# Attention with probabilities as the stationary operand, one exponential for two key tiles, and the next head's projections placed between score steps

### Which function is being tuned?

```python
q = rms_norm(q, q_gain); k = rms_norm(k, k_gain)          # head dim 128, 8 heads
k_mean = mean(k over each block of 256 keys)               # 8 blocks
gate = q . k_mean, only for blocks wholly in the past
sel_idx = top_k(gate, 3)                                   # 3 past blocks per query
s = q . k * 128**-0.5 - slope[head] * (t - key)            # in selected blocks and the own block
probs = softmax(s)                                         # causal inside the own block
o = (probs @ v) over heads, then o @ w_o, added to the residual stream
```

### What was edited?

The diff does the following, in D alone apart from constants.

- The scores of two key tiles (one block of 256 keys) go to one bank of the accumulators, and one exponential reads both. The slope term that differs between the two tiles moves into the second score matmul, whose stationary operand `esl` is now built per head.
- The probabilities become the stationary operand, 128 queries at a time, and the values the moving one, 128 columns and a column of ones, so that one matmul gives both the values' sum and the denominator. The result has queries on the partitions; it is divided on VectorE, transposed on TensorE and copied.
- The projections of head h+1 are a generator, and `tick` takes 19 pieces of it between the 36 score steps of head h. Buffers for q, k, v and the masks are doubled, and banks are given out by purpose: three for scores, two for projections, two for sums, one for the rest. Scores run two steps ahead.
- Copies of k, q and the mask move from ScalarE to VectorE, and the causal mask from GpSimd to VectorE. Without the logarithm and exponential of the denominators, ScalarE has one exponential per step.
- The weights of the output projection are loaded before the last head's attention, in place of the normalised input, and no longer before the first head.

The core of it, without the removed lines:

```diff
+    id9 = np.zeros((128, 9))
+    id9[np.arange(8), np.arange(8)] = 1.0
+    pk.add('id9', id9)
+    colv = np.zeros((128, 8, 2))
+    for h in range(8):
+        colv[32 + h, h, :] = 1.0
+        colv[64, h, 1] = 128.0 * slopes[h]
+    pk.add('colv', colv.reshape(128, 16))
...
+def make_rh0():
+    slopes = np.array([2.0 ** (-(i + 1)) for i in range(8)])
+    rh0 = np.zeros((72, S_LEN), dtype=np.float32)
+    rh0[32:40] = -slopes[:, None] * (np.arange(S_LEN) % 256)[None, :]
+    rh0[64] = 1.0
+    return rh0
...
+                pt_ = sb("pt", [128, NPT, 2, 256], BF16, pc)
+                rec = sb("rec", [128, 2, 2], F32, pc)
+                aot = sb("aot", [128, 2, 2, 128], BF16, pc)
...
+                for b in range(2):
+                    S.dma('pool', rh[0:72, b, :], rh0_d)
+                    S.memset('dve', vh[:, b, :, HD:VW], 1.0)
+                S.ts('dve', qgs[:], P('q_gain'), SCALE, ALU.mult)
+                load_head(1)
+                MISC = PS[7]
+                a_rr, s_rr, p_rr, o_rr = [0], [0], [0], [0]
+                def bank(rr, lst):
+                    rr[0] += 1
+                    return PS[lst[(rr[0] - 1) % len(lst)]]
+                def proj(hh, first=False):
                     b = hh % 2
+                        S.op('dve', lambda e, par=par: e.tensor_scalar(
+                            out=esl[0:72, b, par], in0=cst[0:72, CO['id9']:CO['id9'] + 9].unsqueeze(2).to_broadcast([72, 9, 128]),
+                            scalar1=cst[0:72, CO['colv'] + hh * 2 + par:CO['colv'] + hh * 2 + par + 1], scalar2=None,
+                            op0=ALU.add),
+                            ins=[cst[0:72, CO['id9']:CO['id9'] + 9], cst[0:72, CO['colv']:CO['colv'] + 16]],
+                            outs=[esl[0:72, b, par]])
...
+                    def A(n):
+                        for t1 in (n, n + 1) if first and n in (0, 2) else ():
+                            rms_tile(t1, 'g_mix', 1, lambda c, t1=t1: xn(c, t1 * TT, TT))
+                        ps = bank(a_rr, [5, 6])
                         for k in range(NC8):
                             S.mm(ps[:], wh[:, b, j, k, :], xn(k, tt * TT, TT), k == 0, k == NC8 - 1)
                         S.act(sq[:, n % 2, :], ps[:], AF.Square)
+                        pst[n] = ps
+                    def B(n):
+                        S.mm(MISC[:], ones_bf[:], sq[:, n % 2, :], True, True)
+                        S.act(rtD[n % 2][:], MISC[:], AF.Ln, bias=EPS, scale=1.0 / HD)
                         S.act(rsD[n % 2][:], rtD[n % 2][:], AF.Exp, scale=-0.5)
+                    def C(n):
                         j, tt = tiles[n]
                         d32 = q32[:, n % 2, :]
                         if j == 1:
+                            S.stt(d32, pst[n][:], P('k_gain'), rsD[n % 2][:], ALU.mult, ALU.mult)
+                            S.copy('dve', kT_[:, b, tts(tt)], d32)
+                            S.reduce(ksum[:, b, 2 * tt:2 * tt + 2], d32.rearrange("p (a b) -> p a b", b=256), ALU.add)
+                        elif tt < 2:
+                            S.stt(qT_[:, b, tts(tt)], pst[n][:], qgs[:], rsD[n % 2][:], ALU.mult, ALU.mult)
                         else:
+                            S.stt(d32, pst[n][:], P('q_gain'), rsD[n % 2][:], ALU.mult, ALU.mult)
+                            S.ts('dve', qT_[:, b, tts(tt)], d32, SCALE, ALU.mult)
+                    for n in range(10):
+                        if n >= 2:
+                            C(n - 2)
+                        if first and 1 <= n <= 8:
+                            B(n - 1)
+                        if n < 8:
+                            A(n)
+                        if not first and 1 <= n <= 8:
+                            B(n - 1)
+                        yield
+                    for tt in (2, 3):
+                        for i4 in range(4):
+                            i8 = tt * 4 + i4 - 8
+                            S.mm(MISC[:, i8 * 8:(i8 + 1) * 8], q32[:, tt % 2, i4 * 128:(i4 + 1) * 128], ksum[:, b], True, True)
+                    S.tt('dve', gs[:], MISC[:, 0:64].rearrange("p (a b) -> p a b", b=8),
...
+                    S.tt('dve', msk[:], gs[:], top8[:, :, 2:3].to_broadcast([128, 8, 8]), ALU.is_lt)
+                    S.ts('dve', msk[:], msk[:], -30000.0, ALU.mult)
+                    yield
                     for g4 in range(4):
+                        ps = bank(a_rr, [5, 6])
                         for i4 in range(4):
                             i = g4 * 4 + i4
                             for k in range(NC8):
                                 S.mm(ps[:, i4 * 128:(i4 + 1) * 128], xn(k, i * 128, 128), wh[:, b, 2, k, :],
                                      k == 0, k == NC8 - 1)
+                            if i4 == 1:
+                                yield
+                        S.copy('act', vh[:, b, g4 * 4:(g4 + 1) * 4, 0:HD], ps[:].rearrange("p (a b) -> p a b", b=HD))
+                        if g4 < 2:
+                            for i4 in range(4):
+                                S.transpose(MISC[0:8, i4 * 128:(i4 + 1) * 128], msk[:, g4 * 4 + i4, :], ident)
+                            S.copy('dve', rh[0:8, b, 1024 + g4 * 512:1024 + (g4 + 1) * 512], MISC[0:8, :])
+                        yield
+                    if hh + 2 < NH:
+                        load_head(hh + 2)
...
+                def attention(hh, side, nside):
+                    b = hh % 2
+                    steps, taken = [0], [0]
+                    late = []
+                    def tick():
+                        steps[0] += 1
+                        while side is not None and taken[0] * 34 < steps[0] * nside:
+                            taken[0] += 1
+                            next(side, None)
+                    def emit_s(jq, n):
+                        own = n == jq
+                        c0 = 128 if own else 0
+                        ssel = 8 if (own or jq <= 3) else n
+                        ps = bank(s_rr, [2, 3, 4])
+                        q0 = jq * 256
+                        for par in range(2):
+                            lo = q0 + (c0 if par else 0)
+                            w = q0 + 256 - lo
+                            o = ps[:, par * 256:par * 256 + w]
+                            kt = 2 * n + par
+                            S.mm(o, kT_[:, b, kt * 128:(kt + 1) * 128], qT_[:, b, lo:lo + w], True, False)
+                            S.mm(o, esl[0:72, b, par, ssel, :], rh[0:72, b, lo:lo + w], False, True)
+                        pb = pt_[:, p_rr[0] % NPT]
+                        p_rr[0] += 1
+                        tot = 384 if own else 512
+                        dlt = 2 * jq - 2 * n + 1
+                        S.act(pb.rearrange("p a b -> p (a b)")[:, 0:tot], ps[:, 0:tot], AF.Exp,
+                              bias=cst[:, CO['ab'] + hh * 17 + dlt:CO['ab'] + hh * 17 + dlt + 1])
+                        if own:
+                            S.tt('dve', pb[:, :, 0:128], pb[:, :, 0:128],
+                                 tri_bf[:].unsqueeze(1).to_broadcast([128, 2, 128]), ALU.mult)
+                        return pb
+                    def emit_pv(jq, n, pb, pod):
+                        own = n == jq
+                        for par in range(2):
+                            for qi in range(2):
+                                if own and par and not qi:
+                                    continue
+                                col = 0 if (own and par) else qi * 128
+                                S.mm(pod[:, qi * VW:(qi + 1) * VW], pb[:, par, col:col + 128], vh[:, b, 2 * n + par, :],
+                                     n == 0 and par == 0 and qi == 0, own and (par == 1 or qi == 0), skip_group_check=True)
+                    def finish(jq, pod):
+                        r = rec[:, jq % 2, :]
+                        pv = pod[:, 0:2 * VW].rearrange("p (a b) -> p a b", b=VW)
+                        S.recip(r.unsqueeze(2), pv[:, :, HD:VW])
+                        S.tt('dve', aot[:, jq % 2], pv[:, :, 0:HD], r.unsqueeze(2).to_broadcast([128, 2, HD]), ALU.mult)
+                        def tail():
+                            ps = bank(s_rr, [2, 3, 4])[:].bitcast(BF16)
+                            for qi in range(2):
+                                S.transpose(ps[:, qi * 128:(qi + 1) * 128], aot[:, jq % 2, qi, :], idb[:])
+                            S.copy('dve', ao[:, hh, jq * 256:(jq + 1) * 256], ps[:, 0:256])
+                        late.append(tail)
+                    work = [(jq, n) for jq in range(8) for n in range(jq + 1)]
+                    LA = 2
+                    pbs = {}
+                    pods = {}
+                    for i in range(LA):
+                        pbs[i] = emit_s(*work[i])
+                    for i, (jq, n) in enumerate(work):
+                        if i + LA < len(work):
+                            pbs[i + LA] = emit_s(*work[i + LA])
+                        tick()
+                        if n == 0:
```

(109 more changed lines are left out.)

### Where does the old version spend its time?

The page is one execution under the profiler, slowest core; times in us unless marked ns, Lnnn a source line. Parts: engine busy times, 40 slices in busy tenths (PEclk is TensorE's granted clock), DMA queues, the critical chain, the costliest instruction groups (busy, mean ns, idle before and its releaser), DMA issues.

```text
span 2768.3 us, 37361 instructions; the slowest of 8 cores (2730.0 to 2768.3 us)
## 1 busy us (share of the span) xinstructions
PE 1979.0 (71%) x11760; PEld 1077.1 (39%) x11760; DVE 796.5 (29%) x1623; ACT 959.5 (35%) x1834; POOL 444.7 (16%) x597
## 2 busy tenths in 40 slices
PE   3999992941369995557678777777794369995456
PEld 1344430310135553223345545545541235553223
DVE  2321103431433331434411111111134433331433
ACT  2311015211122221334576666676612122221323
POOL 0010004110210012144011111111101210012143
PEclk9999995875689997577799999999997679997577
DMA  9899999996159997321386666886651159997433
GB/s 242 173 128 153 138 142 141 121 158 131 62 178 322 328 314 193 125 86 44 47 103 72 82 78 81 102 98 72 123 94 69 61 172 309 325 317 209 131 124 120
DMA packets 125951, 413.01 MB, mean 149 GB/s; under 512 B 34864, under 2 KB 34864, under 8 KB 101168
## 3 DMA queue, kind: packets, MB, share of 16 engines
q0 software_dynamic: 64352, 188.76, 44.9%
q1 hardware_dynamic: 60816, 220.65, 24.6%
q10 hardware_dynamic: 576, 1.05, 0.2%
HBM read 427.99 MB, written 205.78 MB: 229 GB/s over the span
## 4 chain that ended last, share of the span: by engine, by line
PE 57%; issue 15%; ACT 9%; DMA 9%; DVE 7%; POOL 2%; DVEq 0%; ACTq 0%; POOLq 0%; SPq 0%
PE ps L256 53%; PE ps L260 5%; ACT sq L273 3%; DMA gb<-ysd,slots 3%; DMA xt<-xsd 3%; ACT pt L273 2%; DMA h<-xT 2%; DMA ring<-w 1%; DVE gb L294 1%; POOL pt L276 1%; POOL h L276 1%; ACT rt L273 1%; ACT rtD L273 1%; DVE ao L276 1%; DVE tc L276 1%
## 5 line engine op out<-in xcount | busy, mean ns | idle before, releaser
L256 PE MATMUL ps<-xTT,ring 128*128 128x384 bf16 (+1 forms) x2304 | 354.7, 315 | 2.5 <-DVE xTT L300 2.0
L256 PE MATMUL ps<-sq,ones_bf 128*128 128x512 bf16 x288 | 136.7, 489 | 286.0 <-ACT sq L273 273.2
L256 PEld LDWEIGHTS ps<-xTT,ring 128*128 128x128 bf16 x2304 | 215.3, 98 | 140.7 <-issue 5.3
L256 PE MATMUL ps<-glu,dg 128*128 128x512 bf16 x992 | 216.5, 381 | 6.2 <-DVE dg L276 6.2
L273 ACT ACTIVATE pt<-ps,cst_s 128x256 bf16<-128x256 f32 x576 | 209.5, 488 | 0.0
L260 PE MATMUL ps<-cst_s,gb 128*128 128x128 f32 x256 | 62.1, 424 | 198.7 <-DVE gb L294 155.0
L256 PEld LDWEIGHTS ps<-sq,ones_bf 128*128 128x128 bf16 x288 | 28.8, 100 | 446.8 <-issue 446.8
L256 PE MATMUL ps<-pt,vh 128*128 128x256 bf16 x576 | 148.2, 266 | 61.9 <-POOL pt L276 39.0
L273 ACT ACTIVATE sq<-h 128x512 bf16<-128x512 f32 x192 | 113.2, 623 | 216.0 <-PE ps L256 149.1
L256 PE MATMUL ps<-ring,hdn 128*128 128x512 bf16 x800 | 179.3, 379 | 0.4 <-DVE hdn L276 0.2
L256 PE MATMUL ps<-xgA,w 128*128 128x512 bf16 x768 | 175.1, 392 | 3.3 <-DVE h L294 3.3
(11 more groups left out here) (181 smaller groups left out, 2797.6 us busy)
## 6 DMA issues: line engine op xcount, KB each, us to landing
w<-w_moe POOLq DMA_DIRECT2D x96, 1024.0 KB
ring<-w SPq DMA_DIRECT2D x96, 1024.0 KB
ysd<-ysb SPq DMA_DIRECT2D x96, 512.0 KB
xt<-xsd SPq DMA_DIRECT2D x32, 768.0 KB
xsd<-zt SPq DMA_DIRECT2D x16, 1024.0 KB
ysd<-zt SPq DMA_DIRECT2D x9, 1024.0 KB
yT<-h SPq DMA_DIRECT2D x32, 256.0 KB
h<-xT SPq DMA_DIRECT2D x28, 256.0 KB
```

The source lines that it names most:

```text
L256: return self.op('pe', lambda e: e.matmul(out, lhsT=lhsT, rhs=rhs, start=start, stop=stop, **kw), ins=[lhsT, rhs], outs=[out], inc=inc)
```

### How fast was the old version?

| What | Value |
|---|---|
| Time, median of 3 runs (lowest to highest) | 2767.01 us (2758.22 to 2770.92) |
| The profiled execution's own time | 2769.39 us |
| Its span, slowest core | 2768.3 us |
| Spans of all 8 cores | 2730.0 to 2768.3 us |
| TensorE busy, share of the span | 1979.0 us, 71% |
| ScalarE busy | 959.5 us, 35% |
| VectorE busy | 796.5 us, 29% |
| GpSimd busy | 444.7 us, 16% |

### What was expected?

TensorE was to bound each head at 56 us plus 8 of gaps; seven heads of 64 us and a last of 29 make 477 us in place of 627, a gain of 150. Forecast 2610 us, range 2560 to 2660.

### Did it help?

Change in run time: -3.7%.

The kernel takes 2662.1 us after the change (median; 2657.63 to 2669.73), against 2768.97 us of the kernel before in the same measurements. The ratio is 0.963, with a 95% interval of 0.959 to 0.967: 3.7% faster. The forecast was 2610 us, 2560 to 2660, so the direction was right, the gain two thirds of the forecast, and the time 2 us above the range.

What follows compares the result with a forecast made beforehand.

Steps and rivals of the forecast that it cites:

- the new form has less work: In a full head after the change, TensorE has the most work, 56 us, with about 38 us of ScalarE beside it.
- the gaps: In heads with projections, a projection tile waits for the one two before it, with two banks: 8 us a head.
- the transfers: Weight conversions set a floor near the forecast; output weights queued behind them may cost ten us or more.
- The floor of 480 us: Transfers in the stretch of attentions and projections: a DMA share of 0.77 over 627 us, read as 480 us.
- the forecast of 477 us: First to last exponential: seven heads of 64 us and a last one without projections at 29, a gain of 150.
- 0.6 us for both: On ScalarE, each of a head's 36 exponentials takes about 0.6 us, as the square of 512 columns, 0.59.

### Why the prediction had the sign and missed the size

The prediction said that TensorE would become the engine with the most work and take 56 us of a head, that gaps would add 8 us, and that seven heads of 64 us and a last one of 29 would make 477 us, where the old attention took 627. Measured are 532.5 us: seven heads of 72 us on average and a last one of 30.

- **Right: the new form has less work.** TensorE is busy for 57 us in a full head, and for 425 us in the whole stage, where it was 489. Most of that comes from the probabilities as stationary operand: with the old form of the values' sum put back alone, TensorE's work rose by 42 us, the stage by 43, and the ratio to the kernel before from 0.963 to 0.985. One exponential for two key tiles is worth less: with two of them ScalarE had 39 us more and the stage was 28 us longer, of which 20 were TensorE's own work at a lower granted clock (0.88 in place of 0.92), for a reason that no run shows.
- **Wrong: the gaps.** This is the step that failed, by the size of a term and not by its mechanism: 15.2 us of idle TensorE in a full head, where 8 were allowed. The prediction named the mechanism: with two accumulator banks a projection's matmuls wait for the product of two tiles earlier. It counted the matmuls, the square, the logarithm, the exponential and the product, 4.6 us, less the 3.3 us in which TensorE has work, 1.3 us a turn. The trace shows 42 such waits of 1.93 us on average, 80.9 us in all or 11.6 a head. In half of them the sum was about right, 1.44 us. In the other half the wait was 2.41 us, because the causal mask of a score step stood ahead of the product in VectorE's queue and waited for exponentials, while the product's own factor had been ready for 1.36 us.
- **Left out: the other waits.** The remaining 3.6 us of a full head's idle time were put at nothing. The largest of them is the wait for the divided sums before they can be transposed, 18.7 us in the stage.
- **The clock behind the waits.** Behind 16 of the 26 longest waits (1.99 us and more) eight matmuls took 2.4 to 3.6 us in place of 1.89, at the lower level of the granted clock. With a third bank the matmuls of k and q cost 16 us less, but TensorE's work in the whole stage only 6 us less, so this is a small part of the miss.
- **Open in the prediction, and not seen: the transfers.** Neither the conversions nor the output weights held TensorE up: the output projection began 2.6 us after the last exponential did. The floor of 480 us that the prediction read from two windows was too high: over the whole old stage of 628.6 us the DMA share was 0.72, which makes 453 us, and with three banks the stage took 474.

The main cause of the outcome: the gain of 3.7% is about what the new form of scores and values gives, and the placing of projections between score steps added next to nothing to it, because the two banks that it left them, where they had seven in turn before, took back what the overlap gave. From first to last, the exponentials of one head took 40.1 us in the kernel before and 28.4 with the new form and no placing, 12 us less; a full head as a whole fell by the same 12 us, from 84 to 72, with the placing. With three banks for the projections and two for the scores, and the placing as it is, the kernel took 0.940 of the time before; the waits for the product went from 81 us to none, the scores waited 26 us instead, and the stage fell from 535 to 474 us. With three banks and no placing at all it took 0.966, the same as the changed kernel's 0.963. With two banks and no placing it took 1.012. So, by division of these ratios, a third bank is worth 2.4% with the placing and 4.5% without it, and the placing 2.6% with three banks and 4.8% with two.

That the stage with three banks comes so near the forecast of 477 us is in part luck: its gaps are of about the size that was allowed, 6.9 us in a full head, but they are waits of the scores and transposes and not the ones that were counted.

The Trainium skill, "Perfetto Trace Analysis", section "Optimization Strategy" (under "Identifying Performance Opportunities"), says that the same gap coming back on the engine that should be full can mean that the next tile finds no room in the buffers. The trace agrees: a gap of 1.93 us on average came back 42 times, and a third bank ended it.

What the mask's place in VectorE's queue costs was read from the trace and not tried by moving it. With a third bank 21 products are still 1.4 to 2.2 us late behind a mask, and TensorE waits for none of them. Not tried apart either: the copies moved from ScalarE to VectorE, and the mask moved from GpSimd to VectorE. Before, TensorE waited 39.0 us in the stage for masked probabilities, after the change 6.4, so that this move may hold a part of what is here put down to the new form.

### What carries over to other kernels?

Before work is placed between the steps of another loop, count the buffers that its own chain needs: the time from a tile's first matmul to the last read of its bank, with the waits in every in-order queue on the way, divided by the time between two tiles when TensorE isn't held up. In the kernel with three banks a bank was held for 8.7 us on average and the tiles of a head began 3.6 us apart, which makes 2.4, so two banks were too few and three enough. One bank moved from the scores to the projections gave 2.4%, nearly what the placing gives once it has that bank. The trace also suggests, untried, to put the operation that frees a bank ahead of those that wait for the other loop, where the engine takes them in order.

### What was not expected of the hardware?

- The exponential of 128 x 512 from the accumulators with a bias column takes 680 to 687 ns, the square of the same size without one 597. The column rather than the function makes the difference: in other phases of the same kernel a sigmoid of this size takes 687 ns with a bias column and 597 without. The Trainium skill, "ScalarE: Activation LUTs", section "What ACT_TABLE_LOAD costs", gives about 93 ns for each such operand, one value per partition read through a pointer; the difference of 0.09 us agrees. The prediction had put 0.6 us for both.
- Waits of the same length did not always end alike: of eight waits of 2.64 us, five were followed by eight matmuls in 2.36 to 3.17 us, at the lower level of the clock for a part of them or all, and three by eight in 1.89 us.
- With three banks the share of the 16 DMA engines in the stage is 0.97 over 474 us, where it was 0.75 over 535, so that the transfers now nearly fill it. No wait of TensorE points at them yet. Whether a shorter stage would meet this as its next limit wasn't tried.
